# Expert products in two rows: all products with the main weights of a chunk, then all with the low weights

## The diff under test

The products of a chunk are done in two rows. The first has the sixteen products with the main weights (both halves, all slices), the second the sixteen with the low weights, into the same PSUM columns. TensorE waits for the main weights ahead of the first row and for the low weights ahead of the second. At chunk 8 only the products with the main weights of six slices stand between the two waits for the hidden values. The number and shapes of the products stay the same.

```diff
-            def product(e, j, ks):
+            def product_hi(j, ks):
                 moving = xp if j < 8 else hid
                 for m in range(2):
                     out = pairs[j % 2][:, m, 0:2 * CAP]
                     for k in ks:
-                        cols = slice(m * P, (m + 1) * P)
-                        wh, wl = ehi[j % NES][:, k, cols], elo[j % NES][:, k, cols]
-                        nc.tensor.matmul(out, wh, moving[:, k, :], start=(k == 0), stop=False)
-                        ins = nc.tensor.matmul(out[:, HI], wl, moving[:, k, HI], start=False, stop=(k == KD - 1))
+                        nc.tensor.matmul(out, ehi[j % NES][:, k, m * P:(m + 1) * P], moving[:, k, :],
+                                         start=(k == 0), stop=False)
+
+            def product_lo(j, ks):
+                moving = xp if j < 8 else hid
+                for m in range(2):
+                    out = pairs[j % 2][:, m, HI]
+                    for k in ks:
+                        ins = nc.tensor.matmul(out, elo[j % NES][:, k, m * P:(m + 1) * P], moving[:, k, HI],
+                                               start=False, stop=(k == KD - 1))
                 return ins
 
             def body(e, i, g, before, after):
                 for j in range(NCH):
-                    wait_lo(pe, e, j)
+                    pe.wait_ge(e_hi, NCH * e + j + 1)
                     wait(pe, summed, NCH * e + j - 1)
                     if j == 0:
                         pe.wait_ge(x_lo, 3 * e + 3)
                     if j == 8:
                         if after:
                             x_rows(e + 1)
                         pe.wait_ge(h_lo, 4 * e + 3)
-                        product(e, j, range(6))
+                        product_hi(j, range(6))
                         pe.wait_ge(h_lo, 4 * e + 4)
-                        ins = product(e, j, range(6, KD))
+                        product_hi(j, range(6, KD))
                     else:
-                        ins = product(e, j, range(KD))
+                        product_hi(j, range(KD))
+                    wait_lo(pe, e, j)
+                    ins = product_lo(j, range(KD))
                     ins.then_inc(mm5, 1)
```

## The program it belongs to

```python
gate, idx = lax.top_k(aff.T, cap)
xe = jnp.take(t, idx, axis=0)
hid = jax.nn.silu(jnp.einsum("ecd,edf->ecf", xe, w_gate)) * jnp.einsum("ecd,edf->ecf", xe, w_up)
ye = jnp.einsum("ecf,efd->ecd", hid, w_down) * gate[..., None].astype(h.dtype)
out = jnp.zeros_like(t).at[idx.reshape(-1)].add(ye.reshape(-1, D))
```

## Where the time went without the edit

| what | before |
|---|---|
| median of three runs | 2477.19 us |
| profiled execution, its own time | 2479.48 us |
| span of the profile | 2477.5 us |
| granted TensorE clock, mean share of full speed | 0.973 |
| TensorE products, busy | 2337.7 us (94%) |
| TensorE weight loads, busy | 2051.0 us (83%) |
| VectorE busy | 1209.7 us (49%) |
| ScalarE busy | 913.4 us (37%) |
| products with main weights (tokens, hidden) | 2048 and 1024 |
| products with low weights (tokens, hidden) | 2048 and 1024 |

### Profiler output for the unedited kernel

How to read it: one execution, slowest core, us unless ns; L and a number is a source line. 1 busy time by engine, 2 the same in 40 slices (tenths; PEclk the granted TensorE clock), 3 DMA queues, 4 the chain that set the end, 5 groups by cost and what they waited for, 6 DMA issues and landing times. The chain is left out here.

```text
span 2477.5 us, 36530 instructions
## 1 busy us (share of the span) xinstructions
PE 2337.7 (94%) x14401; PEld 2051.0 (83%) x14401; DVE 1209.7 (49%) x1752; ACT 913.4 (37%) x1458; POOL 476.2 (19%) x297
## 2 busy tenths in 40 slices
PE   7999989998899999999999999479999999999997
PEld 5877765666788888888878878369999999999997
DVE  6444445545323230000144543757676776667773
ACT  6443443444500011211120033235555554555652
POOL 0011101110200000000000000234454343453442
PEclk9999998999999999999999999679999999999998
DMA  6310000001011112222245454477888887888882
GB/s 192 98 34 18 26 18 18 26 18 43 14 39 36 40 34 77 85 88 83 84 161 166 150 193 148 146 232 257 275 272 277 267 275 248 264 282 277 254 277 51
DMA packets 327844, 343.34 MB, mean 139 GB/s; under 512 B 11664, under 2 KB 308368, under 8 KB 327184
## 3 DMA queue, kind: packets, MB, share of 16 engines
q1 hardware_dynamic: 315024, 309.83, 39.0%
q0 software_dynamic: 12672, 31.46, 4.8%
HBM read 297.22 MB, written 44.04 MB: 138 GB/s over the span
## 5 line engine op out<-in xcount | busy, mean ns | idle before, releaser
L2250 PE MATMUL bank_pair<-tokens_hi_lo,ehi 128*128 128x320 f32 x2048 | 536.4, 348 | 6.0 <-DVE tokens_hi_lo L2087 3.3
L2251 PE MATMUL bank_pair<-tokens_hi_lo,elo 128*128 128x160 f32 x2048 | 484.9, 237 | 0.0
L2006 ACT ACTIVATE ehi<-eraw 128x2048 fp32r<-128x2048 f32 x192 | 364.6, 1907 | 85.5 <-PE bank_pair L2251 66.5
L2251 PEld LDWEIGHTS bank_pair<-tokens_hi_lo,elo 128*128 128x128 f32 x2048 | 394.0, 192 | 0.0
L2250 PEld LDWEIGHTS bank_pair<-tokens_hi_lo,ehi 128*128 128x128 f32 x2048 | 387.2, 189 | 6.5 <-issue 6.5
L2076 DVE TENSOR_TENSOR elo<-eraw,ehi 128x2048 fp32r<-128x2048 f32 x141 | 332.0, 2354 | 25.0 <-ACT ehi L2006 20.8
L1980 POOL TENSOR_TENSOR elo<-eraw,ehi 128x2048 fp32r<-128x2048 f32 x47 | 235.5, 5011 | 380.9 <-ACT ehi L2006 380.8
L2250 PE MATMUL bank_pair<-hidden_hi_lo,ehi 128*128 128x320 f32 x1024 | 265.3, 346 | 0.0
L2251 PE MATMUL bank_pair<-hidden_hi_lo,elo 128*128 128x160 f32 x1024 | 241.3, 236 | 0.0
L1344 PE MATMUL bank_pair<-hT_hi,whi 128*128 128x512 f32 (+1 forms) x576 | 204.0, 354 | 1.2 <-PEq L1136 1.2
L1345 PE MATMUL bank_pair<-hT_lo,whi 128*128 128x512 f32 (+1 forms) x576 | 204.0, 354 | 0.0
(11 more groups left out here) (275 smaller groups left out, 4072.5 us busy)
## 6 DMA issues: line engine op xcount, KB each, us to landing
eraw<-in_w_eg SPq DMA_DIRECT2D x64, 1024.0 KB, 6.8
eraw<-in_w_eu SPq DMA_DIRECT2D x64, 1024.0 KB, 6.4
eraw<-in_w_ed SPq DMA_DIRECT2D x64, 1024.0 KB, 6.0
raw<-in_w_in SPq DMA_DIRECT2D x64, 512.0 KB, 4.1
scratch_g<-sig SPq DMA_DIRECT2D x24, 640.0 KB, 3.5
sig<-scratch_g SPq DMA_DIRECT2D x24, 640.0 KB, 3.9
xt<-in_x SPq DMA_DIRECT2D x10, 512.0 KB, 4.9
scratch_m<-acc SPq DMA_DIRECT2D x8, 640.0 KB, 4.7
```

The lines of the kernel that those rows point to most:

```text
L2006: nc.scalar.activation(ehi[j % NES][:], eraw[j % NER][:], ACT.Copy).then_inc(e_hi, 1)
L2250: nc.tensor.matmul(out, wh, moving[:, k, :], start=(k == 0), stop=False)
L2251: ins = nc.tensor.matmul(out[:, HI], wl, moving[:, k, HI], start=False, stop=(k == KD - 1))
```

## Forecast, written ahead of the run

TensorE was taken to bound the expert stage. With the pace unchanged, new waits at chunk 8 of 15 x 0.25 + 1, about 4 to 5 us, were added, giving 2481 us, range 2464 to 2486.

## On the chip

The edit hardly moved the run time (+0.32%).

The change made the kernel slower: 2486.25 us (median of 11 runs, 2481.46 to 2488.57) beside 2477.11 us of the kernel before (11 runs, 2476.06 to 2479.36). The ratio is 1.0032, with a 95% interval of 1.0024 to 1.0040, which is 6 to 10 us. The runs of the change fall into two groups, four from 2481.46 to 2483.60 us and seven from 2486.22 to 2488.57 us; the profiled execution is of the upper group. The prediction was 2481 us with a range up to 2486; the time lies at that edge, 0.25 us above it. Of the three outcomes that were given chances, "slower" (0.35) came, and not the likeliest, "within 0.2%" (0.42).

The account below looks back on a forecast made before the run.

Parts of the forecast that it names:

- TensorE bounds the stage: Expert stage: TensorE runs the 6144 products from 1633 to 2460 us, so their pace and any new wait move the end.
- Waiting later for the low weights gives nothing: Start of each chunk: the wait for the low weights was not felt before, so moving it later gains nothing.
- A new wait of 0.2 to 0.3 us in 15 experts and about 1 us in the last, 4 to 5 us in all: Chunk 8: twelve main products cover until 2029.66 us, the last low part is ready at 2029.83, so TensorE waits.
- The pace stays at 0.26 us a pair: All chunks: main row at 0.15 us a product, low row at 0.11, as in alternation, so no gain from order.
- The loads set the low step: Low row: 0.11 us is what a weight load takes beside the short 160-column product.
- The other side, like loads in a row going faster by 5 ns: Low row: 0.005 us saved in each of 3072 low products, 15 us back, about 2466 us; chance of faster 0.23.

## Afterwards

### Why the prediction was right in direction and too small

The measured 9.1 us (2486.25 against 2477.11 us) have two causes of about equal size. The reordered chunk 8 makes TensorE wait for the last quarter of the hidden values: 4.0 us by the trace, of which 0.35 us stayed when the wait was taken out, and with chunk 8 alone reordered the kernel took 2481.11 us beside 2478.23. And the products in rows go a little slower than the alternating ones, with no wait in it: 5.0 us in all other chunks by the trace, and with the rows kept and the wait removed the kernel took 2480.72 us beside 2478.23. The two timed parts, 2.9 and 2.5 us, add up to 5.4 us, close to the 5.3 us of both together in the same comparison (2483.55 us, with the low-weight wait at the head of the chunk). That is short of 9.1, but the intervals overlap (0.15% to 0.35% there, 0.24% to 0.40% for the change), and the traces show the same extra in the chunks.

The change was not run again in that comparison, so what makes up the other 3 us stays open, and whether its second wait costs anything outside the chunks with it. Four of the eleven runs of the change took 2481.46 to 2483.60 us, within the range of the kernel with the low-weight wait at the head (2481.37 to 2485.92). One thing does differ between the profiled executions, and not with the order of the products: the clock where the loop over the experts goes back. TensorE is idle there for 2.3 to 2.6 us before and after the change, and over the 10 us from where the clock fell the mean granted clock was 0.66 of full speed in these two, so for a part at the lower level of 1.2 GHz, and 0.83 with chunk 8 alone reordered, with the wait removed and with the low-weight wait at the head. The chunk behind it took 7.84 and 7.72 us in the first two and 6.3 to 6.6 us in the other three. The sums by chunk (4.0 and 5.0 us) leave it out; a run's time holds it.

The forecast of 2481 us held the wait alone. The upper end of the range, 2486 us, was not worked out from any term, so it was luck that it reached as far as the slower pace took the time.

- **TensorE bounds the stage.** Right: its first expert product started at 1633.0 us in both profiles, and what was added in the expert stage came out in the span (8.5 us in both).
- **Waiting later for the low weights gives nothing.** Right: with that wait moved back to the head of the chunk a chunk still took 4127 or 4140 ns.
- **A new wait of 0.2 to 0.3 us in 15 experts and about 1 us in the last, 4 to 5 us in all.** Right in place and nearly in size. The reasoning was to set the cover (twelve products at 0.15 us instead of 24 in alternation) against the chain sum, product, main part, low part of the last hidden quarter. Measured by how much longer chunk 8 got, it is 0.27 us in the eight experts inside the loop, 0.12 us in the seven outside of it and 0.96 us in the last. The prediction took one expert of the loop for all. In the loop the chain ends 0.16 us later: VectorE starts the elementwise product that makes the hidden values some 0.445 us after the first load of chunk 8 there and 0.287 us outside. Its records show a register operation ahead of the semaphore wait there, which they do not outside.
- **The pace stays at 0.26 us a pair.** This is the step that failed, the term of the sum that was mis-sized: from the steps between loads before the change it was taken as zero; it was 5.0 us outside of the chunks 8. In the alternation a low load follows 108.4 ns after the main load and a main load 148.4 ns after the low one, 256.8 ns a pair. In rows, past their first steps, the step of the main products is 146.7 ns and of the low ones 111.6 ns, 258.3 ns. The main row gained 1.7 ns a product and the low row lost 3.2. Rows read to 0.01 us cannot show 1.5 ns, but the 2816 pairs outside of the chunks 8 make 4.2 us of the 5.0 by it; the rest lies mainly in the chunks with transposes, which grew somewhat more. The zero rested on the assumption that each step depends only on its own product, and the runs show that it depends on the order too.
- **The loads set the low step.** Borne out, though no run changed the load itself: with 128 columns in place of 160 the low step stayed at 112 ns. The Trainium skill, in "TensorE: Matmul & The Clock Gate", section "LDWEIGHTS (loading the stationary operand)", puts a weight load at its number of columns over 1.2 GHz. That is an estimate of 107 ns for 128 columns, and the low steps in the traces, 108.4 and 111.6 ns, lie 2 to 5 ns above it.
- **The other side, like loads in a row going faster by 5 ns.** The opposite: low steps in a row are 3 ns slower.

Why the low step is 111.6 ns in a row and 108.4 ns in the alternation is not settled. It is not the second wait, not the number of columns and not the shared PSUM columns; each was taken away alone and the plain chunk stayed at about 4127 ns or above. Products in rows of two ran at the alternation's pace in some chunks (4107 ns) and slower than the rows in others (4160 ns), with the same order of products. So the order alone does not set the pace. What else does was not shown, beyond that the pace of rows of two changed at transposes; of the orders tried here only the alternation took 4107 ns in all its plain chunks.

### What to carry to other kernels

Work that stands between two waits is cover for whoever makes the second one ready: before products are reordered, add up what is left ahead of each wait and set it against the chain behind it, for the experts inside and outside of a loop. With thousands of equal products, take the step from many of them (a whole chunk, five chunks), since a nanosecond that one row of a timeline can't show is 3 us here. Putting like products together saved nothing here, where the step of the short ones did not depend on their columns any more; where a row must be kept, leave the ready slices of both kinds ahead of the wait.

### What the runs showed of the hardware that was not expected

- A product of 160 columns and one of 128, each with its own weight load of 128 columns, took the same step in a row, 112 ns; one of 320 columns took 146.7 ns.
- An unchanged sequence of products ran at two steady paces, with no wait in either: rows of two at 4107 or 4160 ns a chunk. In rows of sixteen (4127 or 4140 ns) only the first steps of the row of main weights differ.
- The same chain between engines took 0.16 us longer inside the loop than in the unrolled experts; inside, VectorE's records have a register operation ahead of the wait for the semaphore.
